# The near bias of attention made once for eight heads on eight partitions, and repeated over 128 partitions by the transfer that stores it

## The chip, the cores and the metric

One Trainium2 chip, one core. The metric is the device time of one execution, in microseconds, taken as the median of several runs. TensorE makes the matrix products, ScalarE and VectorE take their results out of PSUM and do the pointwise work, GpSimd prepares weights here, and SyncE only issues transfers and waits.

## The reference

Two network blocks for 512 tokens of 1024 features, in float32. The first is a mixer of convolutions and gates, a layer of 16,384 experts from which each token takes 128 rows, and a gated projection. The second has a state-space layer, attention with a feed-forward layer after each, and gated projections. The change is in the attention. Its scores get a bias for each of 8 heads that depends only on the distance of query and key, through one of 32 buckets:

```
bias = rel_bias[t5_causal_bucket(rel)].astype(f32).transpose(2, 0, 1)
s = s + bias[None, :, None]
s = jnp.where(rel <= 0, s, NEG_INF)
pm = jax.nn.softmax(s, axis=-1)
attn = pm[:, :, 0] - lam * pm[:, :, 1]
```

## The kernel before

The kernel is one program with explicit semaphores; each engine has its own list of instructions, written out by hand, stage after stage: `setup, mixer, w_out, peer, ple_a, final_a, ssm_in, ssm, glu, up0, down0, ple0, attn, up1, down1, ple1`. Activations stand transposed, features on the partitions and 512 tokens along a row. `P` is 128, `HEADS` is 8, `BUCKETS` is 32, `SKEW` is 384.

**Weights.** All weights come as slabs of 128 output features (a slab of attention is 512 KB). SyncE loads them into `wring`, four slots; GpSimd splits each slab into a float16 and a bfloat16 part (`split`, lines 2725 to 2728) into one of two places of `wsp`; TensorE multiplies with 24 products of 128x512 in `product` (line 582). SyncE loads slab s after GpSimd has split slab s - 4. GpSimd splits slab s after it has landed and after TensorE has begun with slab s - 1.

**Attention, in order.** Eight tiles of keys (`w_k`), eight of queries (`attn_q`), then the values (`w_v`, in two halves), then the scores and the softmax head by head, then `attn_o`. Each key or query tile is 24 products on TensorE and one eviction on VectorE (`scale_tile`, line 1898). Each tile of queries is followed on TensorE by a statistic product for the norm of the heads (`group_stat`, line 934, two records): ScalarE squares a tile, TensorE sums it, ScalarE takes the root (line 1572), VectorE makes the reciprocal (line 2441) and scales the tile (line 2443). Query tiles are scaled by VectorE only after all eight have been evicted.

**The bias.** Only distances below 256 need a table; what is farther has one value, `far`, which softmax lets one subtract from the whole row. `relb` holds the 32 bucket values of each head and a row of a very low value for what lies in the future, 33 rows; `onehot`, 33x384, picks the bucket for each of 384 distances. One product for each head, with the head's column of `relb` repeated 128 times as the weights, gives 384 distances on all 128 partitions (lines 1076 to 1081). The products stand two and two behind the key tiles 4 to 7. ScalarE evicts each into `bias_sb` and subtracts it from `far` (lines 1738 to 1743). SyncE then stores all of it in memory (`biasD`, 128 rows of 8 x 384), waits, and reads it back with a row pitch one element shorter, so that partition p gets its distances shifted by p (lines 526 to 532). VectorE adds this `near_bias` to the scores (line 2648). Both transfers, and the waits in front of them, stand in SyncE's queue between the first four slabs of `attn_q` and the last four:

```
stream("attn_q", ahead=True)
sp.wait_ge(b_ev, HEADS)
sp.dma_start(biasD.ap().rearrange("p (h m) -> p h m", m=SKEW), bias_sb).then_inc(b_stored, 16)
sp.wait_ge(b_stored, 16)
sp.dma_start(near_bias, bass.AP(biasD, P - 1, [[HEADS * SKEW - 1, P], [SKEW, HEADS], [1, 2 * P]])).then_inc(b_back, 16)
stream("attn_q", rest=True)
```

`relb`, `onehot` and the vectors `lam` are loaded at the beginning of `ple0`, the stage before. `cols` holds all gains and biases that are used as one value per partition; it is allocated fourth in each partition's memory, and most tiles lie behind it.

Of the kernel before, what the change touches and what calls it, by code (L numbers as in the profile page):

```python
# [11 lines left out]
ACT = mybir.ActivationFunctionType  # L12
AX = mybir.AxisListType.X

P = 128
SEQ, D = 512, 1024
KT = D // P
NT = SEQ // P
# [3 lines left out]
HD = 64  # L22
# [21 lines left out]
for _name, _n in [("g_mix", KT), ("conv_a_w", CONV_A * TA), ("conv_a_b", TA), ("ln_a_g", TA), ("ln_a_b", TA),  # L44
                  ("conv_b_w", CONV_B * TB), ("ln_c_g", TC), ("ln_c_b", TC), ("b_s", HEADS_C), ("g_ffn", KT), ("g_ple", KT), ("g_final", KT), ("ssm_norm", KT),
                  ("ssm_d", KT), ("kv_norm", KT), ("k_norm", 1), ("attn_norm", KT), ("q_norm", 1), ("subln", 1),
                  ("ffn_norm0", KT), ("ffn_norm1", KT), ("ffn_w0", 3 * 2 * FT), ("ffn_w1", 3 * 2 * FT),
                  ("ffn_b0", 2 * FT), ("ffn_b1", 2 * FT), ("ple_norm0", KT), ("ple_norm1", KT), ("far", HEADS)]:
    COLS[_name] = _at
    _at += _n  # L50
# [22 lines left out]
def build(nc, A, first=0, last=99):  # L73
# [24 lines left out]
    with ctx:  # L98
# [50 lines left out]
        def col(name, i=0, n=1):  # L149
            return cols[:, COLS[name] + i:COLS[name] + i + n]  # L150
# [182 lines left out]
        KQ = view(Z, 0, 2 * HEADS, SEQ)  # L333
        bias_sb = view(Z, 8192, HEADS, SKEW)
        vt = view(R, 0, NT, D)
# [3 lines left out]
        ee = view(Z, 8192, 3, 2, SEQ)  # L339
        relb = R[0:BUCKETS + 1, 12288:12288 + HEADS * P]  # L340
        onehot = R[0:BUCKETS + 1, 13312:13312 + SKEW]
# [81 lines left out]
        def _(sp):  # L423
# [54 lines left out]
            for name in stages:  # L478
# [7 lines left out]
                if name in PLES:  # L486

                    if name == "ple_a":
                        sp.wait_ge(row_used, UNITS * TOPK - 4)
                        sp.dma_start(pT_a, A["p_ple_a"]).then_inc(p_loaded, 16)  # L490
                        stream(name, ahead=True)
                        sp.dma_start(spar, A["ssm_par"]).then_inc(ssm_loaded, 16)
                        sp.dma_start(kpow, A["ssm_k"]).then_inc(ssm_loaded, 16)
                        sp.dma_start(jnum, A["ssm_j"]).then_inc(ssm_loaded, 16)
                        sp.dma_start(sbc, A["ssm_bc"]).then_inc(ssm_loaded, 16)
                    if name == "ple0":
                        sp.dma_start(relb[0:BUCKETS, :].rearrange("b (h p) -> b h p", p=P), A["relb"])\
                          .then_inc(kv_loaded, 16)
                        sp.dma_start(onehot, A["onehot"]).then_inc(kv_loaded, 16)
                        sp.dma_start(lamv, A["lam"]).then_inc(kv_loaded, 16)  # L500
                    stream(name, rest=(name == "ple_a"))
# [23 lines left out]
                if name == "attn":  # L525
                    stream("w_k")
                    stream("attn_q", ahead=True)
                    sp.wait_ge(b_ev, HEADS)
                    sp.dma_start(biasD.ap().rearrange("p (h m) -> p h m", m=SKEW), bias_sb).then_inc(b_stored, 16)
                    sp.wait_ge(b_stored, 16)  # L530
# [12 lines left out]
        def _(pe):  # L543
# [517 lines left out]
            if stage("attn"):  # L1061
                for i in range(HEADS):
# [8 lines left out]
                    if i == NT:  # L1071
# [3 lines left out]
                        pe.wait_ge(gn_ready, G0["attn"] + 2 * KT)  # L1075
                    for h in range(2 * (i - NT), 2 * (i - NT) + 2):
                        if h >= 0:
                            if h >= 2:
                                pe.wait_ge(b_ev, h - 1)
                            pe.matmul(banks[6 + h % 2][:, 0:SKEW], relb[:, h * P:(h + 1) * P], onehot,  # L1080
                                      start=True, stop=True).then_inc(b_mm, 1)

# [109 lines left out]

                pe.wait_ge(b_ev, HEADS)
                value_half(0)
# [50 lines left out]
        def _(ac):  # L1245
# [488 lines left out]
            if stage("attn"):  # L1734
                scale_out("attn", S_attn)
                ac.wait_ge(col_mm, 1)
                ac.activation(s_col, stat_bank[:, 0:NT], ACT.Copy).then_inc(s_ready, 1)
                for i in range(HEADS):
                    for h in range(2 * (i - NT), 2 * (i - NT) + 2):
                        if h >= 0:  # L1740
                            ac.wait_ge(b_mm, h + 1)
                            ac.activation(bias_sb[:, h, :], banks[6 + h % 2][:, 0:SKEW], ACT.Identity,
                                          bias=col("far", h), scale=-1.0).then_inc(b_ev, 1)
                ac.drain()
# [965 lines left out]
        def _(po):  # L2710
# [47 lines left out]
            for name in stages[1 + stages.index("peer") if "peer" in stages else 1:]:  # L2758
# [26 lines left out]
                def beside_attention():  # L2785

                    po.wait_ge(b_ev, HEADS)
                    po.memset(eps_sums, EPS)
# [72 lines left out]
def _ins():  # L2861
# [7 lines left out]
    for name in ("ple_a", "ple0", "ple1"):  # L2869
        shapes["p_" + name] = (P, 2, SEQ)  # L2870
    shapes.update({"ssm_par": (P, 3, GROUPS), "ssm_bc": (P, 4, GROUPS, GC),
                   "ssm_k": (P, 2 * CH), "ssm_j": (P, NCH), "lam": (P, 4, HD), "relb": (BUCKETS, HEADS, P),
                   "onehot": (BUCKETS + 1, SKEW)})
# [13 lines left out]
def _lay_out(inputs):  # L2887
# [65 lines left out]
    rb = g["rel_bias_2"]  # L2953
    out["relb"] = np.ascontiguousarray(np.broadcast_to(rb[:, :, None], (BUCKETS, HEADS, P)))

# [23 lines left out]
    blocks = {k: column(np.ascontiguousarray(v)) for k, v in c.items()}  # L2979
    blocks["far"] = np.broadcast_to(rb[BUCKETS - 1], (P, HEADS))  # L2980
    out["cols"] = np.concatenate([blocks[k] for k in COLS], axis=1)
# [18 lines left out]
```

## Time and profile before

| | |
|---|---|
| median of 3 runs | 2936.93 us |
| lowest and highest | 2934.94 and 2936.96 us |
| span of the profiled execution | 2932.7 us |
| its own time outside the span | not given; the median of the runs is 4.2 us above the span |
| TensorE busy | 2623.4 us, 89% |
| VectorE, ScalarE, GpSimd busy | 1944.2, 831.2, 1679.6 us |
| key tiles, from the first product to the last bias product | 2237.2 to 2292.3 us |
| store of the bias, issue and time to landing | 2293.0 us, 5.7 us |
| read back, issue and time to landing | 2298.7 us, 5.8 us |

The profile is of one execution. Its times count from the start of the span. PE is TensorE's product, PEld its load of weights, DVE is VectorE, ACT ScalarE, POOL GpSimd, SP SyncE; a q behind the name is the engine's queue of instructions that only wait or issue. A float32 product shows as two records. An engine's busy share says little by itself; what counts is who waits for whom at the place of the change.

### The profile page before, as it was taken

What the parts mean: (1) busy time and instruction counts of PE and PEld (TensorE: products, weight loads), DVE (VectorE), ACT (ScalarE), POOL (GpSimd) and SP (SyncE); (2) the same over time, 40 slices, a digit from 0 to 9 for tenths busy, and PEclk for the clock granted to TensorE, in tenths of its full rate; (3) what the DMA queues carried; (4) which work ended last, traced back from release to release, by engine and by line L of the source; (5) the groups of instructions that cost most, each with busy time, mean ns of one, the idle gap of its engine ahead of it and who ended that gap; (6) DMA issues with size and microseconds to landing.
All of it is one profiled execution on the core that took longest, in us unless ns stands there. A gap on an engine that the chain in (4) does not pass through costs nothing.

```text
span 2932.7 us, 32377 instructions
## 1 busy us (share of the span) xinstructions
PE 2623.4 (89%) x9810; PEld 1210.9 (41%) x9810; DVE 1944.2 (66%) x3955; ACT 831.2 (28%) x1809; POOL 1679.6 (57%) x1024
## 2 busy tenths in 40 slices
PE   8989888888878888887778999999999988999999
PEld 3454333333333333333333684444444444444444
DVE  8947777777777777777877683666336596566523
ACT  3323222222222222222234461222112246222101
POOL 6544444444444444444535877777776651677776
PEclk9999999999999999999999979999999999999999
DMA  4259999999999999999972322333322320233332
GB/s 144 65 197 421 421 421 419 411 419 414 416 416 403 419 415 415 408 414 418 416 311 69 105 75 86 94 101 108 117 94 86 115 72 8 79 101 102 120 98 82
DMA packets 133244, 696.18 MB, mean 237 GB/s; under 512 B 30011, under 2 KB 31324, under 8 KB 67196
## 3 DMA queue, kind: packets, MB, share of 16 engines
q0 software_dynamic: 73728, 536.90, 44.4%
q1 hardware_dynamic: 59388, 157.74, 16.5%
q8 instruction: 60, 0.98, 0.1%
q14 instruction: 68, 0.56, 0.1%
HBM read 686.72 MB, written 7.86 MB: 237 GB/s over the span
## 4 chain that ended last, share of the span: by engine, by line
PE 30%; DMA 25%; POOLq 16%; DVE 15%; issue 8%; DVEq 3%; ACT 3%; POOL 1%; ACTq 0%; SPq 0%
DMA R<-expert_uv_dram,idx 25%; PE bank L582 17%; PE bank L806 9%; POOLq L2728 8%; POOLq L2726 7%; DVE R L2156 3%; DVE bank L1975 1%; DVE Z L2178 1%; DVE R L1892 1%; POOL R L2753 1%; DVE xt L2441 1%; ACT Z L1429 1%; DVEq L2011 1%; PE bank L975 1%; PE bank L1162 1%
## 5 line engine op out<-in xcount | busy, mean ns | idle before, releaser
L806 PE MATMUL bank<-R,Z 128*128 128x512 f32 x2048 | 975.7, 621 | 226.6 <-ACT Z L1429 221.6
L2753 POOL DMA_INDIRECT R<-expert_uv_dram,idx x512 | 599.7, 1171 | 719.5 <-PE bank L806 669.6
L582 PE MATMUL bank<-R 128*128 128x512 f16 (+1 forms) x3936 | 866.9, 382 | 5.4 <-DVE R L1874 2.6
L2156 DVE SCALAR_TENSOR_TENSOR R<-R 128x1024 f32<-128x1024 f32 x512 | 622.8, 1222 | 203.4 <-DMA R<-expert_uv_dram,idx 201.8
L806 PEld LDWEIGHTS bank<-R,Z 128*128 128x128 f32 x2048 | 383.5, 196 | 801.3 <-issue 422.3
L2725 POOL TENSOR_TENSOR R<-wring,beat 128x1024 f16<-128x1024 f32 (+2 forms) x219 | 448.2, 2047 | 393.6 <-PE bank L582 349.0
L582 PEld LDWEIGHTS bank<-R 128*128 128x128 f16 (+1 forms) x3936 | 383.4, 98 | 487.9 <-issue 29.1
L2727 POOL TENSOR_TENSOR R<-wring,R 128x1024 bf16<-128x1024 f32 (+2 forms) x219 | 510.3, 2330 | 31.8 <-issue 0.3
L1429 ACT ACTIVATE Z<-consts,R 128x128 f32<-128x128 f32 x512 | 177.6, 394 | 322.3 <-DVE R L2168 322.3
L582 PE MATMUL bank<-Z,R 128*128 128x512 f16 x1104 | 239.9, 379 | 1.5 <-POOLq L2728 1.5
L1422 ACT ACTIVATE R<-R 128x2 f32<-128x2 f32 x256 | 52.1, 203 | 608.0 <-DVEq L2158 607.5
L582 PEld LDWEIGHTS bank<-Z,R 128*128 128x128 f16 x1104 | 107.8, 98 | 132.2 <-POOLq L2728 2.5
L1547 ACT ACTIVATE R<-bank,cols 128x512 f32<-128x512 f32 x88 | 68.4, 778 | 324.8 <-DVE bank L2411 324.8
L1915 DVE TENSOR_TENSOR hT<-hT,bank 128x512 f32<-128x512 f32 x32 | 22.0, 688 | 205.7 <-PE bank L582 205.7
L2411 DVE TENSOR_TENSOR bank<-bank,sq 128x512 f32<-128x512 f32 x88 | 61.2, 695 | 131.0 <-PE bank L582 125.7
L582 PE MATMUL bank<-aT,R 128*128 128x512 f16 (+1 forms) x576 | 130.8, 388 | 4.7 <-DVE aT L2220 4.4
L1288 ACT ACTIVATE bank<-hT 128x512 f32<-128x512 f32 x56 | 33.4, 598 | 246.6 <-DVE hT L1915 216.5
L2168 DVE SCALAR_TENSOR_TENSOR R<-R 128x2 f32<-128x2 f32 x256 | 56.4, 220 | 54.5 <-ACT R L1422 42.8
L1892 DVE SCALAR_TENSOR_TENSOR R<-hT,cols,R 128x512 bf16<-128x512 f32 x56 | 90.3, 1631 | 0.8
L582 PEld LDWEIGHTS bank<-aT,R 128*128 128x128 f16 (+1 forms) x576 | 56.9, 99 | 76.7 <-issue 8.5
L2417 DVE SCALAR_TENSOR_TENSOR R<-bank,cols,R 128x511 f32<-128x511 f32 x88 | 65.6, 746 | 15.3 <-issue 15.3
L825 PE MATMUL bank<-aT,Z 128*128 128x512 f32 x144 | 73.6, 592 | 0.0
(366 smaller groups left out, 2511.4 us busy)
## 6 DMA issues: line engine op xcount, KB each, us to landing
wring<-up_dram SPq DMA_DIRECT2D x88, 512.0 KB, 3.4
wring<-down_dram SPq DMA_DIRECT2D x32, 704.0 KB, 4.1
wring<-ple_dram SPq DMA_DIRECT2D x16, 640.0 KB, 3.9
wring<-w_in_dram SPq DMA_DIRECT2D x18, 512.0 KB, 3.5
R<-expert_uv_dram,idx POOLq DMA_INDIRECT x512, 12.3
wring<-glu_dram SPq DMA_DIRECT2D x16, 512.0 KB, 4.2
Z<-w_q_dram SPq DMA_DIRECT2D x11, 512.0 KB, 8.0
wring<-ple_a_dram SPq DMA_DIRECT2D x8, 640.0 KB, 5.9
```

The costliest lines, as they stand in the source:

```text
L582: mm = pe.matmul(bank[:, :], low(w) if i else w, low(v) if j else v, start=(start and c == 0 and p == 0), stop=(stop and c == n - 1 and p ...
L806: mm = pe.matmul(banks[2 * par + c][:, :], diag[:, k % 4, :], pairs[:, slot, 1, c * SEQ:(c + 1) * SEQ], start=(k == 0), stop=(k == TOPK - 1))
L825: mm = pe.matmul(banks[6 + half][:, :], w[:, k * P:(k + 1) * P], aT[:, k, :], start=(k == 0), stop=(k == KT - 1))
L1429: ac.activation(diag[:, k % 4, :], ident, ACT.Copy, scale=actg[:, par, k:k + 1])\
L1547: ac.activation(conv[:, u, gv, :], banks[(2 * u + gv) % NBANK][:, :], ACT.Identity, bias=cols[:, bass.ds(at + b, 1)], scale=cols[:, bass.d ...
L1892: ve.scalar_tensor_tensor(low(parts[:, k, 1, :]), hT[:, k, :], col(gain, k), parts[:, k, 0, :], ALU.mult, ALU.subtract).then_inc(gn_ready, 1)
L2156: dot = ve.scalar_tensor_tensor(pairs[:, slot, 0, :], pairs[:, slot, 0, :], 1.0, ntok[:, T, :], ALU.mult, ALU.mult, accum_out=act[:, par, ...
L2725: po.tensor_tensor(wsp[:, slot, 0, 0:w], src, one.broadcast_to([P, w]), ALU.mult)
L2726: po.drain()
L2727: po.tensor_tensor(low(wsp[:, slot, 1, 0:w]), src, wsp[:, slot, 0, 0:w], ALU.subtract)
L2728: po.drain().then_inc(split_done, 1)
L2753: po.indirect_dma_start(pairs[:, slot, :, :].rearrange("p a b -> p (a b)"), None, A["expert_uv"], bass.IndirectOffsetOnAxis(idx[:, n % 2, ...
```

## The change

The eight products become one, whose weights are the 33x8 table as it is. Its result has one head in each of 8 partitions, and ScalarE evicts it in one instruction, with `far` as one value per partition. The store names each of these 8 partitions' rows 128 times, so that memory holds the same 128 rows of 8 x 384 as before; the read back is unchanged. All waits for eight evictions become waits for one. `relb` is loaded without the repeat, and `far` takes 1 column of `cols` in place of 8.

```diff
-                  ("ffn_b0", 2 * FT), ("ffn_b1", 2 * FT), ("ple_norm0", KT), ("ple_norm1", KT), ("far", HEADS)]:
+                  ("ffn_b0", 2 * FT), ("ffn_b1", 2 * FT), ("ple_norm0", KT), ("ple_norm1", KT), ("far", 1)]:
...
-        bias_sb = view(Z, 8192, HEADS, SKEW)
+        bias_sb = Z[0:HEADS, 8192:8192 + SKEW]
...
-        relb = R[0:BUCKETS + 1, 12288:12288 + HEADS * P]
+        relb = R[0:BUCKETS + 1, 12288:12288 + HEADS]
...
-                        sp.dma_start(relb[0:BUCKETS, :].rearrange("b (h p) -> b h p", p=P), A["relb"])\
-                          .then_inc(kv_loaded, 16)
+                        sp.dma_start(relb[0:BUCKETS, :], A["relb"]).then_inc(kv_loaded, 16)
...
-                    sp.wait_ge(b_ev, HEADS)
-                    sp.dma_start(biasD.ap().rearrange("p (h m) -> p h m", m=SKEW), bias_sb).then_inc(b_stored, 16)
+                    sp.wait_ge(b_ev, 1)
+                    sp.dma_start(biasD.ap().rearrange("p (h m) -> h p m", m=SKEW),
+                                 bias_sb.unsqueeze(1).broadcast_to([HEADS, P, SKEW])).then_inc(b_stored, 16)
...
-                    for h in range(2 * (i - NT), 2 * (i - NT) + 2):
-                        if h >= 0:
-                            if h >= 2:
-                                pe.wait_ge(b_ev, h - 1)
-                            pe.matmul(banks[6 + h % 2][:, 0:SKEW], relb[:, h * P:(h + 1) * P], onehot,
-                                      start=True, stop=True).then_inc(b_mm, 1)
+                        pe.matmul(banks[6][0:HEADS, 0:SKEW], relb, onehot, start=True, stop=True).then_inc(b_mm, 1)
...
-                pe.wait_ge(b_ev, HEADS)
+                pe.wait_ge(b_ev, 1)
...
-                for i in range(HEADS):
-                    for h in range(2 * (i - NT), 2 * (i - NT) + 2):
-                        if h >= 0:
-                            ac.wait_ge(b_mm, h + 1)
-                            ac.activation(bias_sb[:, h, :], banks[6 + h % 2][:, 0:SKEW], ACT.Identity,
-                                          bias=col("far", h), scale=-1.0).then_inc(b_ev, 1)
+                ac.wait_ge(b_mm, 1)
+                ac.activation(bias_sb, banks[6][0:HEADS, 0:SKEW], ACT.Identity, bias=col("far")[0:HEADS, :], scale=-1.0)\
+                  .then_inc(b_ev, 1)
...
-                    po.wait_ge(b_ev, HEADS)
+                    po.wait_ge(b_ev, 1)
```

The new product stands inside the block `if i == NT:` of the key tiles, so behind key tile 4.

## Rows read from the trace of the kernel before

**Rows 1.** The page: its head, and the chain that ended last, by engine.

```profile
span 2932.7 us, 32377 instructions
...
PE 30%; DMA 25%; POOLq 16%; DVE 15%; issue 8%; DVEq 3%; ACT 3%; POOL 1%; ACTq 0%; SPq 0%
```

**Rows 2.** Chain of waits, 2240 to 2400 us: start us, us, what.

```profile
2249.71 20.83 PE bank L582 x96
2270.53 1.48 PE bank L1080 x4
...
2297.61 0.86 PE bank L934 x2
2298.47 5.18 PE bank L582 x24
...
2345.93 3.35 DVE xt L2441
...
2390.97 0.30 DVE bank L2648
```

**Rows 3.** Timeline of TensorE, key tile 6 and query tile 4.

```profile
2278.72 5.35 PE L582 MATMUL bank<-R 128*128 128x512 f16 x24
...
2316.43 5.34 PE L582 MATMUL bank<-R 128*128 128x512 f16 x24
```

**Rows 4.** Timeline of SyncE's queue, 2283 to 2310 us.

```profile
2283.43 0.33 SPq L434 DMA_DIRECT2D wring<-attn_q_dram  x1
...
2292.97 0.33 SPq L529 DMA_DIRECT2D biasD<-Z  x1
2298.66 0.38 SPq L531 DMA_DIRECT2D R<-biasD  x1
2299.16 10.22 SPq L440 DMA_DIRECT2D wring<-attn_q_dram  x4
```

**Rows 5.** Timeline of GpSimd, the last key slab and query slab 4.

```profile
2279.19 1.89 POOL L2725 TENSOR_TENSOR R<-wring,beat 128x1024 f16<-128x1024 f32 x1 [2.60 <-PE bank L582]
...
2310.85 1.90 POOL L2725 TENSOR_TENSOR R<-wring,beat 128x1024 f16<-128x1024 f32 x1 [1.87 <-PE bank L582]
2312.89 2.13 POOL L2727 TENSOR_TENSOR R<-wring,R 128x1024 bf16<-128x1024 f32 x1
```

**Rows 6.** Transfers at 2293 to 2300 us: KB each, us from issue to landing.

```profile
biasD<-Z SPq DMA_DIRECT2D x1, 1536.0 KB, 5.7
R<-biasD SPq DMA_DIRECT2D x1, 1024.0 KB, 5.8
...
wring<-attn_q_dram SPq DMA_DIRECT2D x1, 512.0 KB, 6.6
```

**Rows 7.** Three stretches; the last two columns: DMA engines' busy share, GB/s.

```profile
2148.50:2149.00 0.50, 0.50 (x4) 0.22 (x3) 0.00 (x0) 0.00 (x0) 0.35 (x2) 1.00 1.07 240
2295.00:2296.00 1.00, 1.00 (x7) 0.45 (x5) 0.00 (x0) 0.00 (x0) 1.00 (x1) 1.00 0.98 401
2303.00:2304.00 1.00, 1.00 (x6) 0.56 (x4) 0.80 (x2) 0.00 (x0) 0.00 (x0) 1.00 1.10 413
```

**Rows 8.** TensorE behind two idle times, and the granted clock (third from last).

```profile
14.06 1.87 PE L547 MATMUL bank<-sq,pick 128*4 128x128 f32 x8 [14.06 <-DVEq L414]
16.11 3.35 PE L582 MATMUL bank<-R 128*128 128x512 f16 x9 [0.18 <-POOLq L2728]
...
2243.79 1.58 PE L547 MATMUL bank<-sq,pick 128*4 128x128 f32 x8 [3.21 <-DVEq L1855]
2245.30 3.20 PE L582 MATMUL bank<-R 128*128 128x512 f16 x9
...
2245.00:2246.00 1.00, 1.00 (x4) 0.28 (x3) 0.44 (x2) 0.36 (x1) 0.00 (x0) 0.50 0.32 127
```

**Rows 9.** Timeline of VectorE: fill of relb's last row, first key eviction.

```profile
2247.09 0.91 DVE L2609 MEMSET R<- 1x1024 f32 x1 [0.35 <-issue]
...
2250.32 0.69 DVE L1898 TENSOR_TENSOR Z<-bank,R 128x512 f32<-128x512 f32 x1 [1.10 <-ACT R L1737]
```

More of the change, by code:

```diff
@@ L2871, in _ins @@
     shapes.update({"ssm_par": (P, 3, GROUPS), "ssm_bc": (P, 4, GROUPS, GC),
-                   "ssm_k": (P, 2 * CH), "ssm_j": (P, NCH), "lam": (P, 4, HD), "relb": (BUCKETS, HEADS, P),
+                   "ssm_k": (P, 2 * CH), "ssm_j": (P, NCH), "lam": (P, 4, HD), "relb": (BUCKETS, HEADS),
                    "onehot": (BUCKETS + 1, SKEW)})
@@ L2953, in _lay_out @@
     rb = g["rel_bias_2"]
-    out["relb"] = np.ascontiguousarray(np.broadcast_to(rb[:, :, None], (BUCKETS, HEADS, P)))
+    out["relb"] = np.ascontiguousarray(rb)
     onehot = np.zeros((BUCKETS + 1, SKEW), f)
@@ L2979, in _lay_out @@
     blocks = {k: column(np.ascontiguousarray(v)) for k, v in c.items()}
-    blocks["far"] = np.broadcast_to(rb[BUCKETS - 1], (P, HEADS))
+    blocks["far"] = np.zeros((P, 1), f)
+    blocks["far"][:HEADS, 0] = rb[BUCKETS - 1]
     out["cols"] = np.concatenate([blocks[k] for k in COLS], axis=1)
```

## The prediction

> **What bounds the kernel now.** The head of the page comes first: a span of 2932.7 us, and a chain of work that is mostly TensorE and the transfers of the expert gathers [rows 1]. The change touches neither the gathers nor the large products, so the rest is read in one place, the projections ahead of attention. There the chain of waits is read from 2249 us on. From 2249.71 it is TensorE alone: 96 products of the key projection without a gap, a group of four bias records (two heads) at 2270.53, and after the last bias group the query projection with its statistic products, 5.18 us of products and 0.86 us of statistic each round [rows 2]. So every microsecond that leaves TensorE between 2270 and 2298 leaves the span, as long as nothing else becomes late. From 2345.93 on the chain is VectorE's reciprocals, which follow the last query tile in program order, so they move with it [rows 2]. Each layer stage after that starts from the one before, so a shift there is kept to the end.
>
> Next the queue of SyncE [rows 4] and GpSimd's splitting of the weight slabs [rows 5]. SyncE issues the fourth ahead slab of attn_q at 2283.43, then waits for the last eviction of the bias, issues the store at 2292.97, waits for it to land, issues the read back at 2298.66 and only at 2299.16 the fifth slab (q4, counting q0 to q7). What is queued behind the store's wait is therefore q4, GpSimd's split of q4 waits for that load, and TensorE's fifth query product waits for the split. GpSimd began that split at 2310.85, released by TensorE and not by a load [rows 5]. The load had been there since 2299.16 + 6.6 = 2305.8 [rows 6]. So the store has some 5 us of room now.
>
> **The change part by part.** *TensorE.* Eight products of 33x384 become one with 8 rows out. From 2270.53 to 2297.61 are four key or query tiles and four bias pairs: 27.08 us, less 4 x 5.18 = 20.72, leaves 6.36, or 1.59 a pair [rows 2]. One product costs half a pair, 0.80, if its overhead stays, and 0.86 x 384/512 = 0.65 if it goes by columns like the statistic product. I take 0.72 in the middle; the saving is 6.36 - 0.72 = 5.64 us (5.56 to 5.71). No price is taken off for 8 rows in place of 128, since the columns that stream are the same 384.
>
> *ScalarE, VectorE, loads.* Seven evictions go, the last runs at the same 384 elements a partition; TensorE never waited for them, and ScalarE's next work, the squares of the key tiles, waits for VectorE's last key eviction in either kernel. The fill of relb's last row on VectorE took 0.91 us and becomes a few elements; it lies in front of a wait of 1.10 us for ScalarE [rows 9], so it is worth nothing, and lengthening nothing it costs nothing. The loads of relb and cols get smaller; they are issued 100 us and more ahead of use. The wait of TensorE and GpSimd for b_ev comes true earlier. All of this I cost at zero.
>
> *The store.* This is what decides. It moves the same 1.57 MB (128 x 3072 floats), but its source is 8 partitions instead of 128, read 128 times each, in pieces of 1,536 bytes. The trace has no such transfer. As it stands the store took 5.7 us to land [rows 6], and while it ran the engines moved 401 GB/s at a busy share of 0.98, 25.6 GB/s for one of sixteen [rows 7]: 3.9 us of moving and 1.8 fixed. Bounds from below: the same 5.7 if nothing but bytes count. If the outermost dimension of 8 leaves it on 8 engines: 1.57 MB / (8 x 25.6) = 7.7 + 1.8 = 9.5 us; at the rate of the short pieces of the read back (1.05 MB in 5.8 - 1.8 = 4.0 us, 16.4 GB/s an engine) it is 12.0 + 1.8 = 13.8. From above: all from one engine, 61.4 + 1.8 = 63.2 us.
>
> Is there a limit in the partitions themselves? The nearest rows are from the loads of relb and onehot, which write 32 and 33 partitions: while they ran together with the tail of other loads, the sixteen engines were as busy as ever (1.07) and moved only 240 GB/s, against 413 at a share of 1.10 in the read back, whose pieces are shorter still but go to 128 partitions [rows 7]. I read it so: engines busy at half the rate wait for something at one of the two memories. Taking 240 for 32 partitions and the rate as proportional to the partitions, 8 of them give 60 GB/s: 26.2 + 1.8 = 28.0 us. Taking exactly half of 401 for 32, they give 50: 31.4 + 1.8 = 33.2. I take X = 30.6. This is an estimate, and the row is a mixture of transfers, so the step is the weakest of all.
>
> The Trainium skill speaks against this change in the same place: "SBUF — State Buffer", section "Door 1: The DMA port swizzle", has four neighbouring partitions behind one port and 27.6 GB/s measured for them; by it the 8 partitions are two ports and the store takes about 1.57 MB / 54.4 + 1.8 = 30.7 us, an estimate from that page. No run here shows it yet.
>
> *What is late then.* First the new times without a late load. The first bias product starts at 2270.5 as now; key tile 6 at 2270.5 + 0.72 + 5.18 = 2276.4 (now 2278.72 [rows 3], behind two pairs). The split of the last key slab starts 0.47 us behind that tile, as now (2279.19 [rows 5]), takes 4.17 and ends at 2281.0; the fourth ahead slab is issued at 2281.1 and the store at 2281.5, 11.5 us earlier than now, since the eviction is done by 2272. SyncE then waits X. The read back follows, q4 0.5 us after it (2298.66 to 2299.16 [rows 4]), lands 6.6 us later, is split in 4.17 us (2310.85 to 2315.02, rows of L2725 and L2727 [rows 5]), and TensorE's q4 starts at 2281.5 + X + 0.5 + 6.6 + 4.2 = 2292.8 + X. Unhindered it would start at 2316.43 [rows 3] - 5.64 = 2310.8. So up to X = 18.0 the store is hidden; beyond it TensorE stands still for X - 18.0, and at X = 23.6 the saving is used up. With 30.6 the stall is 12.6 us, the net +6.9 us. While it lasts nothing can be done ahead: VectorE's next instruction is the eviction of q4, and its chain from 2345.93 follows. The bias itself is not what is late: it lands at 2281.5 + 30.6 + 5.8 = 2318 and VectorE first adds it at 2390.97 [rows 2].
>
> *The clock after the stall.* After an idle time of 3.21 us the granted clock was 0.50 (1.2 GHz of 2.4) and nine products took 3.20 us instead of the 9/96 x 20.83 = 1.95 of full speed; after the 14.06 us at the kernel's start nine took 3.35 [rows 2, 8]. A stall of 12.6 us, where none is now, should so cost at least 1.3 us and, with the half clock through a little more than one product, 2.5. I take 1.7.
>
> *Sum.* -5.64 + 12.6 + 1.7 = +8.6 us (rounded) against the span of 2932.7. For the profiled execution only the span is given; the median of the runs shown, 2936.93, stands 4.2 us above it, work around the span that the change does not touch. So 2936.9 + 8.6 = 2945.5 us, +0.29%. By the bounds of this case: 10.0 - 5.7 + 1.3 = +5.6 (2942.5) to 15.2 - 5.6 + 2.5 = +12.1 (2949.0).
>
> **The rivals.** *The store stays short (not slower).* If the partitions of the source set no limit, X is 5.7 to 13.8 and below 18.0; the whole of TensorE's saving stays: -5.64, 2931.3 us, -0.19%. For it: the slow row has two small loads mixed in it, which may be slow for another reason (their descriptors are issued within a microsecond), and they write partitions, while the store reads them. Against it: nothing else in the trace moves so little at a full busy share. The store decides at X = 23.6. The Trainium skill's rule on engines ("DMA: Bandwidth & Descriptors", section "Rules for kernel authors") would confine the transfer to 8 engines, as its outermost dimension has size 8; taken alone it is this rival, with the 9.5 us above; no row shows such a transfer.
>
> *In between.* X between 18 and 24, if readers of one row share what they fetch: the stall is up to 6 us and eats the saving: 2932 to 2938 us, about 2936. Nothing in the profile points to it.
>
> *One engine.* X = 63: stall 45.2, net 45.2 - 5.6 + 1.7 = +41.3, 2978 us. The existing transfers, the 33-partition one too, show no such time, so it gets little.
>
> *The change does not do what it says* would mean a product of 8 rows that costs TensorE as much as before. The column counts speak against it and the most it could take is 0.08 us of the sum.
>
> All tiles allocated behind cols move, as it is 28 bytes shorter in each partition. The gathers' rows land in such tiles through some 1,270 us; 0.1% of that is 1.3 us either way, which the range contains.
>
> **How the numbers follow.** Chances: store limited by its 8 partitions 0.57; store short 0.31; in between 0.07; one engine 0.05. The forecast is the first case, 2945.5. Its own range is 2942.5 to 2949. The 8-in-10 range has to take in the short store too, since that holds 3 in 10: 2930 to 2950. A difference of 0.2% (5.9 us) is about what a measurement of this kernel can tell from none. The short store's -0.19% lies just inside it, so of its 0.31 I give 0.18 to no change and 0.13 to faster; of the first case 0.02 falls within 0.2% and 0.55 above; in between counts as no change, one engine as slower. Together faster 0.13, same 0.27, slower 0.60.
>
> **What would show it.** One bias product of two records and one eviction between the fourth and fifth key tile would leave the key tiles 5.2 us apart after it: the first step. The store issued near 2281.5, and its time to landing is X: 28 to 33 us or below 14. A wait of TensorE before the fifth query tile, put down to GpSimd's split, of about 12 us, with the load of q4 issued near 2312 and not near 2290: the second step. A granted clock of 0.5 right behind it: the third. The distance from there to the end should be as now. The prediction is wrong if X is under 18, or if slabs were split early enough to carry TensorE through.

## The result and the profile after

The changed kernel is slower: median 2953.94 us of 5 runs (2947.2 to 2956.57) against 2936.93 us, +17.0 us. The measured ratio is 1.0051 with a 95% interval of 1.0041 to 1.0062, which is 12 to 18 us; the quotient of the two medians alone would be 1.0058. The profiled execution took 2956.57 us with a span of 2954.8 and is the slowest of the five. Ratios here and below are of fast runs: one execution of the version with each head on 16 partitions (9423.59 us) and one of the version with the store in ScalarE's queue (3153.14 us) were slow and are left out of them.

Timeline of SyncE's queue in the changed kernel, 2262 to 2345 us (start us, us):

```profile
2273.84 16.71 SPq L434 DMA_DIRECT2D wring<-attn_q_dram  x4
2290.59 0.34 SPq L528 DMA_DIRECT2D biasD<-Z  x1
2323.68 0.38 SPq L531 DMA_DIRECT2D R<-biasD  x1
2324.17 2.46 SPq L440 DMA_DIRECT2D wring<-attn_q_dram  x4
```

From the store to the read back behind it are now 33.1 us, where [rows 4] have 5.7; SyncE stands all that time, and the fifth query slab is issued only then.

Timeline of GpSimd at that slab, same kernel:

```profile
2330.78 1.89 POOL L2717 TENSOR_TENSOR R<-wring,beat 128x1024 f16<-128x1024 f32 x1 [18.20 <-DMA wring<-attn_q_dram]
2332.82 2.12 POOL L2719 TENSOR_TENSOR R<-wring,R 128x1024 bf16<-128x1024 f32 x1
```

The split, which was released by TensorE [rows 5], now waits 18.20 us, and for a transfer.

Timeline of TensorE, same kernel:

```profile
2253.00 1.87 PE L547 MATMUL bank<-sq,pick 128*4 128x128 f32 x8 [3.20 <-DVEq L1847]
...
2258.77 20.89 PE L582 MATMUL bank<-R 128*128 128x512 f16 x96
2279.59 0.81 PE L1076 MATMUL bank<-R 33*8 33x384 f32 x2
2280.33 20.89 PE L582 MATMUL bank<-R 128*128 128x512 f16 x96
2301.06 1.02 PE L934 MATMUL bank<-sq,consts 128*128 128x512 f32 x2
...
2319.18 1.02 PE L934 MATMUL bank<-sq,consts 128*128 128x512 f32 x2
2335.05 6.89 PE L582 MATMUL bank<-R 128*128 128x512 f16 x24 [14.85 <-POOLq L2720]
```

One product, and then four tiles without a gap. From the statistic products (L547) to the first query statistic (L934) are 48.06 us; before they were 53.66 (2243.79 [rows 8] to 2297.45). That is the saving on TensorE, 5.60 us (5.5 if one counts from the first of the 96 products, 2249.64 before and 2258.77 now). Then TensorE waits 14.85 us for the split, and the product behind the wait takes 6.89 us instead of 5.34 [rows 3]. Busy time and clock of two stretches of this kernel (columns as in [rows 7]; the clock is third from last):

```profile
2300.00:2310.00 10.00, 10.00 (x44) 4.53 (x43) 6.64 (x5) 2.41 (x4) 6.11 (x4) 1.00 0.44 50
2325.00:2331.00 6.00, 0.00 (x0) 0.00 (x0) 0.18 (x1) 0.00 (x0) 0.22 (x1) 0.50 1.00 363
```

While nothing but the store runs, a share of 0.44 of the sixteen engines is busy, and they move 50 GB/s. At the end of the wait the granted clock is 0.50 (1.2 of 2.4 GHz).

The sum over the profile. From the L547 start to the fifth query product: 82.05 us against 72.64 (2243.79 to 2316.43), +9.4. From there to the end of the span: 619.75 against 616.27, +3.5, of which 1.55 are the slow product and 1.9 lie in the softmax part. That is +12.9 us from the statistic products on, where the change acts. The other 9.2 us of the 22.1 between the spans lie ahead of L547, in stages that the change does not touch. These are taken up below.

### The profile page after: what moved, and what is told of

Read it like the earlier page. It is cut to its first block, busy times and chain, and to the rows that moved or that the text cites. A ratio compares the mean times of both kernels' runs of the same rounds, so it can differ in the third digit from the quotient of the medians.

```text
span 2954.8 us, 32342 instructions
## 1 busy us (share of the span) xinstructions
PE 2622.4 (89%) x9796; PEld 1212.7 (41%) x9796; DVE 1943.0 (66%) x3955; ACT 827.5 (28%) x1802; POOL 1679.3 (57%) x1024
## 4 chain that ended last, share of the span: by engine, by line
DMA 26%; PE 24%; POOLq 21%; DVE 12%; issue 10%; ACT 3%; DVEq 3%; POOL 1%; ACTq 0%; SPq 0%
DMA R<-expert_uv_dram,idx 25%; POOLq L2720 11%; PE bank L582 11%; POOLq L2718 10%; PE bank L806 8%; DVE R L2148 3%; DMA biasD<-Z 1%; DVE bank L1967 1%; DVE Z L2170 1%; POOL R L2745 1%; DVE xt L2433 1%; ACT Z L1424 1%; PE bank L1157 1%; DVEq L2003 1%; DVE R L2160 0%
## 5 line engine op out<-in xcount | busy, mean ns | idle before, releaser
L582 PE MATMUL bank<-R 128*128 128x512 f16 (+1 forms) x3936 | 868.0, 382 | 21.9 <-POOLq L2720 17.5
```

The costliest lines, as they stand in the source:

```text
L582: mm = pe.matmul(bank[:, :], low(w) if i else w, low(v) if j else v, start=(start and c == 0 and p == 0), stop=(stop and c == n - 1 and p ...
```

## The experiments

The first question is why the store takes 33 us: its eight source partitions, its eight engines, the 128 rereads or the short pieces. The second is where the 9.2 us ahead of the change come from, and the third how the late store gets to TensorE. The ratios are to the kernel before, run beside each. "Store to read back" counts from one issue to the other.

| kernel | source of the store | store to read back, us | TensorE's wait for q4, us | ratio (interval) |
|---|---|---|---|---|
| before | 128 partitions | 5.7 | 0 | 1 |
| before again | 128 partitions | 5.7 | 0 | one time, 2937.04 us |
| changed | 0 to 7 | 33.1 | 14.85 | 1.0051 (1.0041, 1.0062) |
| changed again | 0 to 7 | 33.1 | 14.88 | 1.0049 (1.0035, 1.0062) |
| table of gains padded | 0 to 7 | 33.9 | 15.51 | 1.0046 (1.0032, 1.0059) |
| eight partitions, four apart | 0, 4, ... 28 | 11.5 | 0 | 0.9991 (0.9982, 1.0001) |
| heads twice | 0 to 15 | 18.1 | 0 | one time, 2935.18 us |
| heads 16 times | 0 to 127 | 7.5 | 0 | 0.9993 (0.9984, 1.0002) |
| heads 16 times, again | 0 to 127 | 7.6 | 0 | 0.9992 (0.9983, 1.0001) |
| eight products, long pieces | 0 to 7 | 32.8 | 20.64 | one time, 2963.6 us |
| slabs ahead of the wait | 0 to 7 | 33.2 | 9.23 | 1.0028 (1.0018, 1.0038) |
| store from ScalarE's queue | 0 to 7 | 33.8 | 0 | 0.9987 (0.9977, 0.9997) |
| products made twice | 128 partitions | 5.7 | 0 | 1.0022 (1.0013, 1.0031) |

**Each head on 16 partitions.** The 33x128 weights hold each head 16 times; `biasD` is laid out by head, so that the store's dimensions stay 128 x 8 x 384. Of the edit, the tile, the store, the read back and the table:

```diff
-        bias_sb = Z[0:HEADS, 8192:8192 + SKEW]
+        COPIED = 16 * HEADS
+        bias_sb = Z[0:COPIED, 8192:8192 + SKEW]
...
-                    sp.dma_start(biasD.ap().rearrange("p (h m) -> h p m", m=SKEW),
-                                 bias_sb.unsqueeze(1).broadcast_to([HEADS, P, SKEW])).then_inc(b_stored, 16)
+                    sp.dma_start(biasD.ap().rearrange("(j q) m -> j q m", j=COPIED),
+                                 bias_sb.unsqueeze(1).broadcast_to([COPIED, HEADS * P // COPIED, SKEW]))\
+                      .then_inc(b_stored, 16)
...
-                    sp.dma_start(near_bias, bass.AP(biasD, P - 1, [[HEADS * SKEW - 1, P], [SKEW, HEADS], [1, 2 * P]]))\
+                    sp.dma_start(near_bias, bass.AP(biasD, P - 1, [[SKEW - 1, P], [P * SKEW, HEADS], [1, 2 * P]]))\
...
-    out["relb"] = np.ascontiguousarray(rb)
+    out["relb"] = np.repeat(rb, 16, axis=1)
```

> One product and one eviction as in the changed kernel, but the weights hold each head 16 times, so the bias comes out on 128 partitions and the store reads each of them 8 times. What the store costs by theory. 
```profile
2287.00:2290.00 3.00, 2.95 (x14) 1.37 (x14) 0.69 (x1) 0.00 (x1) 1.99 (x2) 1.00 1.06 402
```

The 1,536-byte pieces move at 402 GB/s, as the long ones did before (401 [rows 7]). That the store took 7.5 us and not 5.6 to 6 lies in front of them: its issue began as the issue of a weight slab ended (2283.68 and 2283.64), and by the trace's record of the pieces its first one started 2.6 us later, at 2286.25, where it was 0.8 us in the kernel before (2292.97 to 2293.80). The pieces themselves took 4.6 us against 4.4. The span is 2931.1 us. The ratio of 0.9993 is a smaller gain than the 0.998 of these two theories; the third, of the narrower table, is taken up further down.

**Eight partitions, four apart.** The decisive one, since it keeps eight partitions, 8 as the outermost dimension of the store, 128 rereads, the short pieces and the layout in memory. Of the edit, the store and the table:

```diff
-                                 bias_sb.unsqueeze(1).broadcast_to([HEADS, P, SKEW])).then_inc(b_stored, 16)
+                                 Z[0:4 * HEADS:4, 8192:8192 + SKEW].unsqueeze(1).broadcast_to([HEADS, P, SKEW])).then_inc(b_stored, 16)
...
-    out["relb"] = np.ascontiguousarray(rb)
+    out["relb"] = np.zeros((BUCKETS, 4 * HEADS), f)
+    out["relb"][:, 0::4] = rb
```

> The changed kernel with zero columns between the heads in the weights, so that head h lies in partition 4h; the store reads 8 partitions out of 32, still with 8 as its outermost dimension and 128 rereads. Source partitions: no two of the eight share a group of four, so 8 x 25.6 GB/s, 7.7 + 1.8 = 9.5 us (up to 10.5 with short pieces), hidden, 2931 us, ratio 0.998. Rereading or 8 engines alone: 33 us as in the changed kernel, a stall of about 15 us, 2948 to 2954, ratio 1.004 to 1.006.

Timeline of SyncE's queue in it:

```profile
2287.07 0.80 SPq L528 DMA_DIRECT2D biasD<-Z  x1
2298.53 0.39 SPq L531 DMA_DIRECT2D R<-biasD  x1
```

And the busy time of a stretch within its store:

```profile
2291.00:2297.00 6.00, 6.00 (x29) 2.74 (x28) 0.69 (x1) 0.63 (x1) 4.82 (x3) 1.00 0.53 201
```

11.5 us, and about eight engines' share (0.53) moves 201 GB/s, 25 for one engine, where nearly the same share (0.44) moved 50 from neighbouring partitions. So it was not eight engines, not the rereading, not the pieces and not a limit of each partition by itself: it is that the eight source partitions lie side by side. Eight groups of four instead of two made the rate 201/50 = 4.0 times as high. Of the 11.5 us, 8.8 are the pieces; the first again came 2.3 us behind the issue, behind a slab, which is more than the 1.8 us that the expectation took for everything but the pieces.

**The heads twice.** The same edit as for 16 partitions each, with `COPIED = 2 * HEADS`.

> Each head twice, so the store reads 16 neighbouring partitions, 64 times each, on 16 engines. Source partitions (groups of four share 25.6 GB/s): four groups, 1.57 MB / 102 = 15.4 + 1.8 = 17.2 us, just below the 18.0 at which TensorE would begin to wait; 2931 to 2936 us. Rate by engines alone: 5.7 us. If a partition by itself were the limit (3.1 us per MB and partition, as 8 of them gave 33 us), 16 of them give 17.4, the same; this run shows only how the time scales between 8 and 128.

Busy time of a stretch within its store, and the split of the fifth slab on GpSimd:

```profile
2289.00:2302.00 13.00, 12.89 (x58) 5.88 (x59) 5.32 (x4) 1.83 (x3) 9.47 (x5) 1.00 0.88 100
```

```profile
2310.95 1.89 POOL L2719 TENSOR_TENSOR R<-wring,beat 128x1024 f16<-128x1024 f32 x1 [3.26 <-DMA wring<-attn_q_dram]
```

Sixteen engines are busy (0.88) and move 100 GB/s: twice the 50 from twice the neighbours. Store to read back is 18.1 us, and the split already waits for the slab, but the fifth query product comes only 0.07 us late. The threshold of 18.0 in the prediction was in the right place.

**Long pieces.** The kernel before, with its eight products and evictions, where only the store is changed to read partitions 0 to 7.

```diff
-                    sp.dma_start(biasD.ap().rearrange("p (h m) -> p h m", m=SKEW), bias_sb).then_inc(b_stored, 16)
+                    sp.dma_start(biasD.ap().rearrange("(j q) m -> j q m", j=8),
+                                 Z[0:8, 8192:8192 + HEADS * SKEW].unsqueeze(1).broadcast_to([8, P // 8, HEADS * SKEW]))\
+                      .then_inc(b_stored, 16)
```

> The kernel before with its eight products and evictions, where only the store is changed: it reads partitions 0 to 7, each 16 times, in pieces of 12,288 bytes in place of 1,536. Source partitions: the same 31 to 33 us of the changed kernel's store, issued near 2294; then the fifth query product starts at store + X + 11.3, near 2338, a stall of about 21 us, and the whole 23 us over before, 2958 us. Short pieces theory: the long pieces bring it down to 9.5 us, hidden, 2936 us.

Timeline of SyncE's queue:

```profile
2300.15 0.82 SPq L529 DMA_DIRECT2D biasD<-Z  x1
2332.93 0.39 SPq L533 DMA_DIRECT2D R<-biasD  x1
2333.43 2.29 SPq L440 DMA_DIRECT2D wring<-attn_q_dram  x4
```

32.8 us with pieces eight times as long, and TensorE waits 20.64 us, as expected. One part of the change alone, the source of the store, makes the delay. This one execution is 27 us over before (2963.6 against 2936.4), more than the 23 expected; in its profile 19.2 us of that lie between the statistic products and the fifth query product (91.81 against 72.64), 1.1 behind it and the rest ahead, in stages that the edit does not touch.

**Slabs ahead of the wait.** Only the order in SyncE's queue.

```diff
-                    sp.wait_ge(b_stored, 16)
+                    stream("attn_q", rest=True)
+                    sp.wait_ge(b_stored, 16)
                     sp.dma_start(near_bias, bass.AP(biasD, P - 1, [[HEADS * SKEW - 1, P], [SKEW, HEADS], [1, 2 * P]]))\
                       .then_inc(b_back, 16)
-                    stream("attn_q", rest=True)
```

> The changed kernel with one thing moved in SyncE's queue: the last four slabs of attn_q are issued right behind the store, and only then come the wait for the store and the read back. Queue theory (what delays the fifth slab is only that SyncE stands in its wait): the slab is issued near 2285 us, lands within 7 us, no stall, 2931 to 2934 us, ratio 0.998 to 0.999. Ring theory (the slab's pieces queue behind the store's on the eight engines that carry it): the slab is issued near 2285 but lands only when the store has, near 2318, some 5 to 6 us earlier than in the changed kernel; a stall of about 9 us remains, 2941 to 2945, ratio 1.002 to 1.003.

Timelines of SyncE's queue, GpSimd and TensorE in it:

```profile
2286.81 0.34 SPq L528 DMA_DIRECT2D biasD<-Z  x1
2291.62 17.64 SPq L440 DMA_DIRECT2D wring<-attn_q_dram  x4
2319.98 0.38 SPq L532 DMA_DIRECT2D R<-biasD  x1
```

```profile
2321.38 1.89 POOL L2717 TENSOR_TENSOR R<-wring,beat 128x1024 f16<-128x1024 f32 x1 [12.57 <-DMA wring<-attn_q_dram]
```

```profile
2325.64 8.02 PE L582 MATMUL bank<-R 128*128 128x512 f16 x24 [9.23 <-POOLq L2720]
```

The slab was issued at 2291.62, 28 us ahead of the read back, and had landed only at about 2321.4, behind the store. So SyncE's wait was not the only thing in its way. The trace's transfers show where the slab stood: of the 128 pieces of 4,096 bytes of each of the four slabs, 64 had started by 2314 and the other 64 only from 2319 on, when the store was at its end. That is what comes out if half of each slab goes over the engines that the store does not use, and half stands behind the store's pieces on the eight that it does. The ring theory is right, with its 9 us; the ratio of 1.0028 is inside its 1.002 to 1.003, and the slow product behind the wait is the longest of all here, 8.02 us.

**The store from ScalarE's queue.** SyncE's order as in the last one; `ac.wait_ge(b_ev, 1)` and the store stand behind the eviction.

```diff
-                    sp.wait_ge(b_ev, 1)
-                    sp.dma_start(biasD.ap().rearrange("p (h m) -> h p m", m=SKEW),
-                                 bias_sb.unsqueeze(1).broadcast_to([HEADS, P, SKEW])).then_inc(b_stored, 16)
-                    sp.wait_ge(b_stored, 16)
+                    stream("attn_q", rest=True)
+                    sp.wait_ge(b_stored, 16)
...
+                ac.wait_ge(b_ev, 1)
+                ac.dma_start(biasD.ap().rearrange("p (h m) -> h p m", m=SKEW),
+                             bias_sb.unsqueeze(1).broadcast_to([HEADS, P, SKEW])).then_inc(b_stored, 16)
```

> As the one with the other order, but the store is issued from ScalarE's queue right behind the eviction, near 2273 us. Ring theory: SyncE's slabs are in other rings and pass the store, perhaps at twice their 3.4 us; the store lands near 2306; no stall, 2931 to 2934 us, ratio 0.998 to 0.999. Shared engines theory (an engine that waits for the store's source holds up every ring on it): each slab issued while the store runs takes until the store has landed, a stall of a few us is left, 2936 to 2942.

Issues with us to landing, 2270 to 2345 us of this kernel:

```profile
wring<-attn_q_dram SPq DMA_DIRECT2D x7, 512.0 KB, 11.4
```

The store ran from 2274.99 to 2308.83, 33.8 us as ever, and the slabs of the stretch took 11.4 us in the median, and up to 17.5, instead of the 4.3 that the kernel before shows for its eight slabs. But they passed it, and TensorE does not wait. A slow transfer in a queue of its own is hidden here. That is the queue's doing: the slab issued at 2279.00, behind the store, landed 17.5 us later, 12 us ahead of the store, and was split at once. The gain over the version before is not all of this kind, as the store also starts some 10 us earlier in the stage. This version has the lowest ratio, 0.9987, and is the only one whose interval lies below 1.

**The table of gains padded.**

```diff
-                  ("ffn_b0", 2 * FT), ("ffn_b1", 2 * FT), ("ple_norm0", KT), ("ple_norm1", KT), ("far", 1)]:
+                  ("ffn_b0", 2 * FT), ("ffn_b1", 2 * FT), ("ple_norm0", KT), ("ple_norm1", KT), ("far", HEADS)]:
```

> The changed kernel with 7 unused columns put back into the table of gains and biases, so that every tile behind it stands where it stood in the kernel before. Address theory: the state-space stages (1530 to 1860 us) are as long as before and the runs lie at 2947 to 2949, ratio 1.0035 to 1.004. Scatter theory: nothing in the addresses; the runs spread over 2947 to 2956 as those of the changed kernel, ratio 1.005.

**The changed kernel again.**

> The changed kernel once more, nothing edited. Of the 22 us between the two profiled spans, 9 lie ahead of the change's place. Address theory: they are there again (6 us and more between 1680 and 1860 us of the span). Scatter theory: another profiled execution has other values there, and the 9.5 us between the first key tile and the fifth query tile, with the 33 us of the store, are as they were.

**The kernel before again.**

> The kernel before once more, unedited, for a second profile. All the profiles of edited kernels stand 2 to 9 us behind the first profile of the kernel before when attention begins, in stages that no edit touches, and their clock is low for 20 to 27 us in the softmax part against 17. Scatter theory: the second profile of before stands 2 to 9 us later there as well, and its softmax part has 20 us or more of low clock. Theory that the edits do it: it is within 1 us of the first at both places.

These three belong together. The start of the statistic products ahead of the key tiles in TensorE's timeline, one row from each of four profiles. The kernel before again:

```profile
2246.63 1.87 PE L547 MATMUL bank<-sq,pick 128*4 128x128 f32 x8 [3.21 <-DVEq L1855]
```

the changed kernel again:

```profile
2245.92 1.65 PE L547 MATMUL bank<-sq,pick 128*4 128x128 f32 x8 [3.20 <-DVEq L1847]
```

the padded one:

```profile
2246.52 1.69 PE L547 MATMUL bank<-sq,pick 128*4 128x128 f32 x8 [3.21 <-DVEq L1847]
```

the long pieces, which have the addresses of before:

```profile
2252.60 1.04 PE L549 MATMUL bank<-sq,pick 128*4 128x128 f32 x8 [3.20 <-DVEq L1857]
```

The first profile of the kernel before had 2243.79 [rows 8] and is the earliest of all thirteen profiles; the changed kernel's first had 2253.00 and is the latest. The same two kernels a second time are 0.7 us apart. So the 9.2 us are scatter between executions; the address theory falls, and the padded kernel's runs (2946.4 to 2954.9) are spread like the changed one's. In the second pair of profiles the spans are 2948.0 and 2935.2: 12.8 us apart. Against the first profile of the kernel before, the changed kernel's second has +9.5 up to the fifth query product and +3.7 behind it, 13.2 us where the first had 12.9.

**The products twice.**

```diff
-                            pe.matmul(banks[6 + h % 2][:, 0:SKEW], relb[:, h * P:(h + 1) * P], onehot,
-                                      start=True, stop=True).then_inc(b_mm, 1)
+                            for again in range(2):
+                                mm = pe.matmul(banks[6 + h % 2][:, 0:SKEW], relb[:, h * P:(h + 1) * P], onehot,
+                                               start=True, stop=True)
+                            mm.then_inc(b_mm, 1)
```

> The kernel before with each of the eight bias products made twice, nothing else. From the statistic products in front of the key tiles to the first behind the query tiles 6.4 us more than the 53.7 of before, 60.0. Theory that TensorE's time there goes through to the end one to one: the whole is 6.4 us longer, ratio 1.0022. Theory that part of a shift at this place is given back by later stages: 2 to 4 us longer, ratio 1.0007 to 1.0014.

Ratio 1.0022 (1.0013 to 1.0031), 2943.17 against 2937.27 us, +5.9 us. The eight more products took less than the expected 6.4 us: four products now fill 2.78 us from their start to the next tile's, where two filled 1.49, so eight cost 5.2. These 5.2 us arrive at the end, as far as an interval of 4 to 9 us can tell. In its profile the stretch took 62.2 us, 8.5 more than before; the other 3.4 are two tiles that ran at 7.04 us in place of 5.35 with a lower clock.

**Sixteen partitions a head, again.**

> The version with one product on 128 partitions once more, to narrow its ratio of 0.9993. One to one: 5.6 us under before, ratio 0.9981, with the first result at the edge of its scatter. Part given back: 2 to 3 us, ratio 0.9990 to 0.9993. In both, the 5.6 us are gone between the statistic products ahead of the key tiles and the first query statistic, 48.0 in place of 53.7 us, and the store lands within 8 us.

Ratio 0.9992 (0.9983 to 1.0001), 2934.68 against 2937.27 us: 2.6 us faster, again half of what left TensorE, with an interval that still reaches 1. The stretch was 48.25 us in both profiles of this version against 53.66, so the 5.4 us are gone there. Of these, 1.8 us come back in the softmax part. The chain of waits of the kernel before, at the turn of a head there:

```profile
2433.62 0.93 PE bank L1137 x8
2434.55 0.48 PE bank L1150 x3
2435.02 2.17 PE bank L1162 x8
```

and of the version with 16 partitions a head:

```profile
2430.31 1.59 PE bank L1134 x8
2431.89 0.83 PE bank L1147 x3
2432.72 2.79 PE bank L1159 x8
```

5.21 us for the same nineteen records, not 3.58. The changed kernel has 5.21 there as well (1.24, 0.83 and 3.14). The records are TensorE's own and nothing waits in between, so a stretch of low clock lies on products that set the end. It would be easy to say that the shift of the stage put it there. The chain of the kernel before again, at the same turn of a head, speaks against that:

```profile
2436.42 0.93 PE bank L1137 x8
2437.34 0.48 PE bank L1150 x3
2437.82 3.87 PE bank L1162 x8
```

5.28 us, in a kernel where nothing was shifted. Over the softmax part as a whole, counted from VectorE's 49th to its 81st reciprocal, the two profiles of before, the kernel with the moved slabs and the one with the long pieces took 129.1 to 129.2 us, and the nine others (the changed kernel twice, padded, 16 partitions a head twice, partitions four apart, heads twice, store from ScalarE's queue, products twice) 130.5 to 130.9. So 1.2 to 1.8 us are lost in it in most of the changed versions and in neither profile of before, but not at one fixed turn, and the kernels with the moved slabs and the long pieces, whose fifth query product came 4 and 19 us later, did not lose them. Whether a shift of the stage causes this, or the stretches of low clock fell so, stays open. In the second profile of before the clock was low for 20.5 of the 145 us from 2385 to 2530, as the scatter theory had it, and in the first for 17.1; the kernels with the moved slabs and the long pieces had 13.7, the others 20.5 to 27.3.

## Why the prediction was wrong

It had the sign and the wait, and missed in size: 2945.5 us forecast, 2953.94 measured, 4 us above the range, and +17.0 us is about twice +8.6. Two terms of the sum failed: the length of the store, X, taken as 30.6 us and measured as 33.1, and everything behind the stall, taken as zero and measured as 1.9 us. Against its steps:

**TensorE's saving:** 5.64 forecast, 5.60 measured. Right.

**The store:** 28.0 to 33.2, taken as 30.6; measured 33.1, the upper end. The step is the term X, under-sized by 2.5 us, nearly all of which went into the stall (12.6 forecast, 14.85 measured): net +6.9 forecast, +9.4 measured. Of the 2.5, 1.6 are the pieces: 30.4 us from the first to the last, where the prediction had 28.8. The other 0.9 are the fixed part: 2.7 us in place of 1.8, since the issue of the store now begins as that of a slab ends (2290.59 and 2290.55), and its first piece started 2.3 us later, at 2292.90, not 0.8 as in the kernel before. The prediction took the 1.8 from a store that had nothing ahead of it.

The reason that it gave for X was right in part. From [rows 7] it made the rate proportional to the number of partitions; the run with the partitions four apart shows that eight partitions can give 201 GB/s, and that being neighbours is what counts. For neighbours the proportion holds from 8 to 16 partitions, 50 and 100 GB/s, and not up to all 128, which gave 402. That the 240 of the row came so near is partly luck, as the row is a mixture of transfers, which the prediction says. The row of 413 that it sets beside it is one too: some two thirds of what moved from 2303 to 2304 was a weight slab in pieces of 4,096 bytes, not the read back. The page "SBUF — State Buffer" of the Trainium skill, section "Door 1: The DMA port swizzle", puts four neighbouring partitions behind one port. By it the prediction's estimate was 30.7. Measured for the pieces alone are 1.57 MB in 30.4 us, 52 GB/s for two groups of four, 26 for one, against its 27.6 (the 54.4 of the estimate is two times 27.2, the rate that the page gives for a port in the limit). The page "DMA: Bandwidth & Descriptors" of the Trainium skill, section "Rules for kernel authors", with at most eight engines for an outermost dimension of 8, agrees too: the busy share is 0.44 in the changed kernel and 0.88 with the heads twice. It just is not what costs: alone, it gives 11.5 us, not 33, as the partitions four apart show.

**What is late then:** the queue, the wait of the split and the place where it ends came as forecast; at the threshold of 18.0, the run at 18.1 lost 0.07 us. Not foreseen was that moving the slabs ahead of SyncE's wait would not free them.

**The clock after the stall:** 1.7 forecast, 1.55 measured (6.89 in place of 5.34 us), and 1.70 and 1.36 in the second profile and the padded kernel. Right. With the moved slabs it was 2.7, above the 2.5 that the prediction had as its upper bound.

**Everything behind it at zero:** wrong by 1.9 us in this profile. The prediction said that the distance from there to the end should be as now; the softmax part took longer, with low clock on products that set the end. Why it lay there stays open.

**The sum and its basis.** 6.9 + 1.7 = 8.6 forecast; 9.4 + 1.55 + 1.9 = 12.9 in the profile. That alone would have been 2949.8, just inside the range. The 4.1 us that remain to +17.0 are in stages the change does not touch or around the span, and they are not all in the change: the same kernel compared again was +14.8 us (2951.0 against 2936.2), and padded +13.9. What stays open is the 1 to 2 us between these and 12.9; the interval of the ratio, 12 to 18 us, holds all of them, and does not hold 8.6. The prediction read "work around the span" into the 4.2 us between median and span. That is 1.8 us (2956.57 and 2954.8; 2937.04 and 2935.2 for the kernel before again); the rest, an estimate from that, was that its one profile was an execution some 2.4 us below the median. So the miss has two parts: the terms, 4.3 us together, and a range without room for runs of one kernel that scatter by 9 us. Neither alone would have put the median above 2950 by 4 us.

**The rivals.** The short store was not met, nor the single engine; the run with the partitions four apart shows that the short store is what this change would have been with other partitions: ratio 0.9991 in place of 1.0051.

## What to carry to other kernels

A transfer that reads a few neighbouring partitions can be slow (1.57 MB took 33 us from 8 of them, 5.7 from 128; writing them and other sizes were not tried): before a result is shrunk to few partitions for a product that costs the same either way, ask what the transfer behind it will take, and keep it on all 128 or spread it. Here that removed the loss (0.9993 and 0.9991); whether it left a gain, intervals that reach 1 do not settle. What such a transfer costs the kernel is decided by its queue: count what is issued behind it, in the same queue, even if the issuing engine does not wait. Two kernels that differ by half a percent need more than one profile each before stages that nobody touched are explained.

## What was not expected of the hardware

Neighbouring partitions share a rate: partitions 0 to 7 gave 50 GB/s at a busy share of 0.44, 0 to 15 gave 100 at 0.88, and 0, 4, ... 28 gave 201 at 0.53. These runs do not show that the groups are of exactly four, only that partitions four apart do not share. Waiting engines count as busy in the DMA share: 0.88 with 100 GB/s in one kernel, 1.06 with 402 in another. The store on about eight engines held up only half of each later transfer of its queue, 64 of 128 pieces. Of the low clock: it also came over a dense row of products, 7.04 us for a tile in place of 5.35 in the kernel with its products twice, with no wait of TensorE ahead of it.
